# A mixture-of-experts layer on one core: token gathers of the second job on as bf16 matmuls over a three-part split of h2

## The edit

`h2` is split by GpSimd, right after it is made, into three bf16 tiles that add up to it (three casts, two subtractions over 128x2048). The first gather stays as it was. Each later gather writes the selection matrix in bf16 (`S_b`) and multiplies it with each of the three parts: 12 bf16 matmuls in place of 4 float32 ones. TensorE waits for the split before the second job. The tile `GTT` moves to another buffer, since the parts take its place.

```diff
-        GTT = hA[0:96, 0:2 * P].rearrange("p (t c) -> p t c", t=2)
+        h2_part = [hA[:, 1024 * i:1024 * (i + 1)].bitcast(BF16).rearrange("p (t c) -> p t c", t=NT) for i in range(PARTS)]
...
+        GTT = gB[0:96, 4608:4608 + 2 * P].rearrange("p (t c) -> p t c", t=2)
+        h2_rest = gB[:, 0:2048].rearrange("p (t c) -> p t c", t=NT)
...
+        S_b = fB[:, 3952:4016].bitcast(BF16).rearrange("p (t s) -> p t s", t=2)
...
+            pool.wait_ge(S["h2_ready"], 4)
+            rest = h2
+            for i in range(PARTS):
+                last = nc.gpsimd.tensor_copy(h2_part[i], rest)
+                if i == PARTS - 1:
+                    last.then_inc(S["h2_split"], 1)
+                else:
+                    step(last)
+                    step.settle()
+                    step(nc.gpsimd.tensor_tensor(h2_rest, rest, h2_part[i], ALU.subtract))
+                    step.settle()
+                    rest = h2_rest
...
-            def gather_tokens(t):
-                for half in range(2):
-                    last = mm(bank[3][64 * half:64 * half + 64, :], S_j[:, t, :],
-                              h2[:, t, 512 * half:512 * half + 512], start=(t == 0), stop=(t == 1))
+            def gather_tokens(t, whole):
+                sel, parts = (S_j, [h2]) if whole else (S_b, h2_part)
+                for i, part in enumerate(parts):
+                    for half in range(2):
+                        last = mm(bank[3][64 * half:64 * half + 64, :], sel[:, t, :],
+                                  part[:, t, 512 * half:512 * half + 512], start=(t == 0 and i == 0),
+                                  stop=(t == 1 and i == len(parts) - 1))
                 return last
...
-                gather_first(j + 1)
+                gather_first(j + 1, whole=first)
...
-                gather_second()
+                gather_second(whole=first)
...
             job(0, first=True)
             pe.wait_ge(S["job_tables"], 1)
+            pe.wait_ge(S["h2_split"], 1)
...
-            def select_tokens(slots, own):
+            def select_tokens(slots, own, sel):
 
                 for t in range(2):
-                    last = TS(S_j[:, t, :], slots, own[:, t, :], None, ALU.is_equal)
+                    last = TS(sel[:, t, :], slots, own[:, t, :], None, ALU.is_equal)
```

More of the change, by code:

```diff
@@ L261, in layer_kernel @@
         names = """ones_ready zeroed consts cT_in xT_in ctxT_in norm_in small_in sn_in mr late_in bias_in bias_out bias_split
-        down_in down_scaled gates_ready gates_T gates_T_read ranks_read
+        down_in down_scaled gates_ready gates_T gates_T_read ranks_read h2_split
         cs_ready sq_ready sqv_ready sq_part sqp_ready sq_summed rinv_ready rstd_ready xh_ready mod1_used row1_ready modc_ready hl_ready hx_ready
@@ L1187, in acc, with gather_first, gather_second @@
                 return bank[4 + 2 * t + half]
-            def gather_tokens(t):
-                for half in range(2):
-                    last = mm(bank[3][64 * half:64 * half + 64, :], S_j[:, t, :],
-                              h2[:, t, 512 * half:512 * half + 512], start=(t == 0), stop=(t == 1))
+            def gather_tokens(t, whole):
[5 more added lines that the diff above has]
+                                  stop=(t == 1 and i == len(parts) - 1))
                 return last
-            def gather_first(j):
+            def gather_first(j, whole=False):
                 pe.wait_ge(S["s_ready"], j + 1)
-                gather_tokens(0)
-            def gather_second():
-                gather_tokens(1).then_inc(S["gather_done"], 1)
+                gather_tokens(0, whole)
+            def gather_second(whole=False):
+                gather_tokens(1, whole).then_inc(S["gather_done"], 1)
             def gather_turn(j):
@@ L1216, in gates_turn @@
                 last.then_inc(S["gates_T"], 1)
-            gather_first(0)
-            gather_second()
+            gather_first(0, whole=True)
+            gather_second(whole=True)
             gates_turn()
@@ L1750, in xg_copy, with job @@
                               bank[3].rearrange("p (q h s) -> p q h s", q=4, h=2)).then_inc(S["xg_ready"], 1)
-            def job(j):
+            def job(j, first=False):
                 v.wait_ge(S["gather_done"], j + 1)
@@ L1755, in job @@
                 q = v.value_load(int_q(j + 1), min_val=0, max_val=T // SLOTS - 1)
-                select_tokens(slot_q[:, bass.ds(q * (2 * SLOTS), SLOTS)], RT[:, :, bass.ds(e, 1)])
+                select_tokens(slot_q[:, bass.ds(q * (2 * SLOTS), SLOTS)], RT[:, :, bass.ds(e, 1)],
+                              S_j if first else S_b)
                 v.wait_ge(S["moe_used"], NPAIR * j + GPAIR)
@@ L1779, in job @@
                 TT(ysb, bank[2], g2x, ALU.mult).then_inc(S["y_ready"], 1)
-            select_tokens(slot_no[:, 0:SLOTS], RT[:, :, 0:1])
+            select_tokens(slot_no[:, 0:SLOTS], RT[:, :, 0:1], S_j)
             V.tensor_copy(cnt[:, 2, :], b[:, 2, :]).then_inc(S["ranks_read"], 1)
@@ L1802, in _ @@
             v.wait_ge(S["job_tables"], 1)
-            job(0)
+            job(0, first=True)
             with v.Fori(1, NE) as j:
```

## What the kernel has to compute

```python
h2 = modulate(rmsnorm(x, norm2[l]), sh2, sc2).reshape(Bsz * L, D)
# tokens sorted by expert, blocks of one expert each:
def expert_block(args):
    e, toks, wts = args
    xb = h_pad[toks]                       # the gather
    gu = xb @ w_gate_up[e] + b_gate_up[e]
    gate, up = gu[:, :D_FF], gu[:, D_FF:]
    gate = jnp.minimum(gate, SWIGLU_LIMIT)
    up = jnp.clip(up, -SWIGLU_LIMIT, SWIGLU_LIMIT)
    glu = gate * jax.nn.sigmoid(SWIGLU_ALPHA * gate)
    y = ((up + 1.0) * glu) @ w_down[e] + b_down[e]
    return y * wts[:, None]
```

## The kernel as it stood

| | before |
|---|---|
| median of 3 runs | 1281.38 us (1281.26 to 1282.81) |
| the profiled execution | 1281.08 us |
| its span | 1279.3 us |
| TensorE busy | 1211.6 us, 95% |
| VectorE busy | 393.5 us, 31% |
| GpSimd busy | 45.8 us, 4% |
| mean DMA rate | 355 GB/s |

### Its profile

One profiled execution on the slowest core, in us unless ns is written; L12 is line 12 of the kernel. 1 busy time (PEld: TensorE's weight loads), 2 busy tenths in 40 slices (PEclk: granted clock), 3 DMA queues, 4 the chain that ended last, 5 costly groups with the idle time before them and its releaser, 6 DMA issues.

```text
span 1279.3 us, 15326 instructions
## 1 busy us (share of the span) xinstructions
PE 1211.6 (95%) x5832; PEld 506.9 (40%) x5833; DVE 393.5 (31%) x849; ACT 152.7 (12%) x266; POOL 45.8 (4%) x80
## 2 busy tenths in 40 slices
PE   5999999898999999999999999999999999999996
PEld 3435888754333333333333333333333333333332
DVE  4276331737223222232222222222222222322223
ACT  2131211632010000010000000010000001000001
POOL 4000410100000000000000000000000000000000
PEclk9989999999999999999999999999999999999999
DMA  9689423334999689999999999999997899999995
GB/s 320 236 322 377 176 73 120 107 116 163 401 428 427 287 345 431 427 429 429 428 428 429 430 427 429 429 428 428 429 430 306 367 428 430 429 428 427 430 426 209
DMA packets 43320, 454.45 MB, mean 355 GB/s; under 512 B 5832, under 2 KB 7944, under 8 KB 15136
## 3 DMA queue, kind: packets, MB, share of 16 engines
q1 hardware_dynamic: 40688, 447.77, 83.7%
q0 software_dynamic: 2608, 6.35, 1.6%
HBM read 452.64 MB, written 1.46 MB: 355 GB/s over the span
## 4 chain that ended last, share of the span: by engine, by line
PE 61%; DMA 34%; DVE 3%; ACT 1%; issue 1%; SPq 0%; DVEq 0%; ACTq 0%
DMA ring<-in_w_gate_up 34%; PE bank L1270 23%; PE bank L1298 9%; PE bank L853 6%; PE bank L907 5%; PE bank L1191 3%; PE bank L1249 2%; PE bank L1110 2%; PE bank L775 1%; PE bank L1207 1%; PE bank L1285 1%; DMA hA<-in_ctxT 1%; PE bank L806 1%; PE bank L1095 1%; PE bank L1152 1%
## 5 line engine op out<-in xcount | busy, mean ns | idle before, releaser
L1270 PE MATMUL bank<-ring,fB 128*64 128x512 f32 x2176 | 479.8, 594 | 33.1 <-DMA ring<-in_w_gate_up 32.3
L1270 PEld LDWEIGHTS bank<-ring,fB 128*64 128x64 f32 x2176 | 153.0, 137 | 339.9 <-issue 268.1
L1298 PE MATMUL bank<-ring,modrow 128*64 128x512 f32 x1088 | 248.1, 597 | 0.0
L1759 DVE TENSOR_SCALAR fB<-bank 128x512 f32<-128x512 f32 x34 | 23.5, 691 | 428.5 <-PE bank L1270 428.5
L1298 PEld LDWEIGHTS bank<-ring,modrow 128*64 128x64 f32 x1088 | 79.0, 136 | 137.5 <-issue 133.4
L735 ACT ACTIVATE sS<-fB 128x512 f32<-128x512 f32 x34 | 21.4, 631 | 890.7 <-DVE fB L1759 890.7
L1191 PE MATMUL bank<-cB,fB 128*64 128x512 f32 x280 | 75.3, 617 | 1.0 <-DVE fB L1730 1.0
L853 PE MATMUL bank<-hA,ring 128*128 128x512 f32 (+1 forms) x192 | 70.8, 525 | 0.0
L1249 PE MATMUL bank<-modrow,fB 64*128 64x512 f32 x272 | 67.6, 615 | 0.8 <-DVE modrow L1779 0.8
L907 PE MATMUL bank<-ring,hA 128*128 128x256 f32 x256 | 59.5, 394 | 0.1
L1779 DVE TENSOR_TENSOR modrow<-bank,gB 128x512 f32<-128x512 f32 x34 | 23.5, 691 | 98.7 <-PE bank L1298 98.7
(11 more groups left out here) (331 smaller groups left out, 792.6 us busy)
## 6 DMA issues: line engine op xcount, KB each, us to landing
ring<-in_w_gate_up SPq DMA_DIRECT2D x128, 2048.0 KB, 22.2
ring<-in_w_down SPq DMA_DIRECT2D x64, 2048.0 KB, 21.2
ring<-in_w_mod SPq DMA_DIRECT2D x24, 1024.0 KB, 12.5
ring<-in_w_in SPq DMA_DIRECT2D x12, 1024.0 KB, 10.0
ring<-in_w_out SPq DMA_DIRECT2D x4, 1024.0 KB, 8.9
gB<-mod_rows POOLq DMA_DIRECT2D x3, 512.0 KB, 4.9
hA<-in_xT SPq DMA_DIRECT2D x1, 1024.0 KB, 6.6
hA<-in_ctxT SPq DMA_DIRECT2D x1, 1024.0 KB, 10.3
```

Of the source, the lines that this page charges most:

```text
L1270: last = mm(b[64 * half:64 * half + 64, :], xg[:, k, :], w[:, col + 512 * half:col + 512 * half + 512], start=(first and k == 0), stop=(k ...
L1298: last = mm(bank[2][64 * half:64 * half + 64, :], actT[:, q, 64 * hh:64 * hh + 64], pair(GPAIR + hh)[:, q * 1024 + 512 * half:q * 1024 + 5 ...
```

## Timing with the edit

Run time went up by 0.85%.

| | before | after |
|---|---|---|
| median | 1281.54 us (4 runs, 1281.26 to 1282.81) | 1292.55 us (4 runs, 1290.88 to 1295.75) |
| ratio to before | | 1.0085, 95% interval 1.0069 to 1.0102 |
| the profiled execution, its span | 1281.08 us, 1279.3 us | 1292.88 us, 1291.1 us |
| TensorE busy | 1211.6 us | 1207.4 us |
| VectorE busy | 393.5 us | 402.5 us |

The change makes the kernel 11.0 us slower, 0.85%. TensorE is busy for 4 us less, VectorE for 9 us more, although VectorE was given no work. The slices of the page after show where to look: GpSimd has new work in the tenth slice (about 290 to 323 us), and there the clock granted to TensorE falls. In the two lines, each digit is a slice: for POOL (GpSimd) its busy tenths, for PEclk TensorE's granted clock in tenths of full speed.

What follows compares the result with a forecast made beforehand. TensorE and the weight transfers were taken to set the pace in turns, so only six of 33 gathers count: 1.3 us saved, less 0.5 us allowed for the split's overlap with the router, giving 1280.6 us, range 1278.3 to 1283.5.

Steps and rivals of the forecast that it cites:

- the two restarts of the weight stream: At 452 and 994 us: five gathers before them and one after the last weights save 1.3 us, at most 2.6.
- 0.86 and 0.66 had been put down: In a job's gather: half in float32 takes about 0.86 us, its six bf16 matmuls 0.66, so 0.2 less.
- the second half of a gather: In each job: hidden behind VectorE's copy of the transposed activation, which ends at 717.93 as the gather does; nothing won.
- the split would take about 15 us on GpSimd: From 298.5 to 314 us: subtractions 8.5 us, casts some 6; hidden, as TensorE wants the parts only at 341.
- the split's overlap with the router's VectorE operations: At 302 to 312 us, on the path to the first job: 0.5 us allowed for it.
- The way to slower: At the router: GpSimd's long operations hold VectorE's short ones by 4 us, kernel 1284; slower by over 0.2% had 0.12.

## Looking back

### Why the prediction was wrong

The forecast was 1280.6 us, with a range of 1278.3 to 1283.5; the kernel took 1292.55.

The main cause: the split on GpSimd runs beside the router's chain of small VectorE operations and holds them up. That chain lies on the path to the first job, and the jobs pass every microsecond of its delay on to the end: from the first gate-up matmul on the kernel takes 966.2 us, whether that starts at 324.93 us or, with the split moved, at 311.73. From the router's logits to the first gate-up matmul it takes 21.24 us in place of 9.77. Of these 11.5 us more, 8.9 are VectorE operations held until the GpSimd instruction in flight ended, and 2.6 are TensorE at half its clock after a pause of 8.4 us. With the split done later and all else as changed, the kernel took 1279.92 us against 1281.86 before; with the split in place and the gathers put back to float32, 1293.57.

Point by point:

- **That only the gathers ahead of the two restarts of the weight stream (where it had stopped for an expert with two jobs) and the last one count, 0.2 us each, 1.3 us in all: right in which gathers count; that the sum came out to the tenth is in part luck.** From the first gate-up matmul to the end the kernel takes 1.3 us less (967.4 to 966.2), and the same 966.2 with the split moved to a later time. But half a gather went from 1.01 us to 0.77, where 0.86 and 0.66 had been put down, so each of the six gathers saved 0.24 to 0.25 us: 1.00 from the first gate-up matmul to the first restart (140.29 us before, 139.29 after), 0.24 in the job before the second, 0.25 behind the last weights. That makes 1.5. The two stretches that the weight stream paces took 0.15 and 0.06 us longer than before, which leaves 1.3. And six times the 0.2 that were put down is 1.2, not 1.3.
- **That the second half of a gather gains nothing, being hidden behind VectorE's copy: right.** The job period fell by 0.25 us, one half's gain and not two.
- **That the split would take about 15 us on GpSimd and be done long before TensorE needs it: right** (14.1 us, 300.20 to 314.28; the second job begins at about 354 us).
- **That the split's overlap with the router's VectorE operations costs 0.5 us ("I allow 0.5 us for it"): this is the step that failed.** The term was the largest of the sum, about 11.5 us. The overlap had been seen, and that each of those operations lies on the path, but a number was put down that no row carried. The way to slower was named, GpSimd's long operations holding up VectorE's short ones, at 4 us, and slower by over 0.2% had a chance of 0.12. Even those 4 us were less than half. A bound could have been had from rows: two subtractions of about 4 us and three casts of about 2 stand beside a chain of some ten dependent operations, so if each GpSimd instruction can hold one, up to 14 us are at stake.
- **TensorE's clock was not in the sum at all.** A hold on VectorE leaves TensorE without work, for 8.4 us here, and the granted clock fell to 0.50. With TensorE kept busy through the pause by ten more dummy matmuls the clock stayed at 1.00, the stretch from the logits to the first gate-up matmul took 18.47 us in place of 21.24, and the kernel 1290.04 in place of 1292.55 (by the medians alone the 2.5 us are not clear of the noise).

Why VectorE waits is told by which operations waited. The addition that reads PSUM (0.22 us) and the maximum over one SBUF tile (0.29 for two) ran at full pace beside a GpSimd subtraction; the operations of a tile with a scalar, from SBUF to SBUF, and the scan over two SBUF tiles ended with the GpSimd instruction. With the same split in instructions of 256 columns, holds of 2 to 4 us became holds of about 0.5, and the kernel took 1286.04 us. The Trainium skill, "SBUF — State Buffer", section "Who interferes with whom", states a rule for this: VectorE and GpSimd share one pair of ports, it is "an exclusive lock", taken on VectorE's side by `tensor_scalar` and copies in a two-port mode or, against a GpSimd instruction that reads SBUF, by one with two SBUF inputs; the second to come fully blocks until the first is done. The traces agree with it, down to the operations it exempts: all five GpSimd instructions read SBUF, and the addition and the maximum have one SBUF input each. In which mode the held operations ran, no trace shows. Read beside the five GpSimd instructions it would have made the held chain the likely case.

Not all of the difference between the two profiles comes from the change. VectorE's first operation of the router, the addition of the logits' bias, begins at 302.09 us before and at 303.69 after. GpSimd's split begins only at 300.20, when the profile after is already as late, and the code ahead of it does the same. The granted clock tells where the 1.6 us went. A line has a window and its length; the busy us and the count of instructions of TensorE's matmuls, its weight loads, VectorE, ScalarE and GpSimd; then the granted clock, the DMA share and GB/s. The first is from before, the second from after:

```profile
244.00:248.00 4.00, 4.00 (x24) 3.22 (x23) 3.97 (x13) 4.00 (x12) 0.00 (x0) 1.00 0.00 0
244.00:248.00 4.00, 4.00 (x18) 3.77 (x17) 4.00 (x13) 4.00 (x13) 0.00 (x0) 0.55 0.00 0
```

At about 241 us the profile after is still 0.8 us ahead (VectorE's same reciprocal at 240.56 and 241.36). From 244 to 252 us its clock stands at 0.55 and 0.60, in the profile before at 1.00, and at 272 us it is 1.6 behind (273.72 and 272.11). The profile of the kernel with ten more dummy matmuls has the same dip in the same place. In those with the gathers back in float32 and with the split in pieces of 256 columns, the same reciprocal is already 1.1 and 4.4 us later than before, ahead of the split too; what took these was not traced. Why the clock fell in one execution and not in another stays open as well. It is no effect of the split, which had not begun.

### What to carry to other kernels

Work put on an idle GpSimd is not free because GpSimd is idle: look at what VectorE does in the same microseconds, and if that is a chain of short SBUF operations on the critical path, expect each long GpSimd instruction to hold one of them until it ends. Here moving 14 us of such work by 37 us, to where VectorE had nothing urgent, turned a loss of 0.85% into a gain of 0.15%; where it can't be moved, shorter instructions make shorter holds. And where two limits take turns, count only those copies of a saving that fall where the shortened engine sets the pace: here 6 of 33.

### What the runs showed of the hardware

- A VectorE operation of 32 columns with a scalar, 0.24 us alone, took up to 2.0 us beside a GpSimd subtraction, and two in a row up to 4.1. The hold ended with the GpSimd instruction each time, within about 0.2 us. Two of the router's operations ran across the gaps of less than 0.1 us between GpSimd instructions and took 0.23 us.
- GpSimd itself lost nothing to this: its subtraction of 2,048 columns took 4.05 to 4.09 us beside the router's chain and, moved to a later time, beside an almost idle VectorE.
- Cutting the 5 instructions into 40 of 256 columns made the split a third longer, 18.9 us in place of 14.1.
- In the profile after, TensorE paused from about 307.2 to 315.6 us. Its granted clock stood at 1.00 in the window from 304 to 308 us, at 0.66 from 308 to 312 and at 0.50 from 312 to 320, so work done after the pause paid for it: the first gather took 3.68 us in place of 1.94.
- Six bf16 matmuls over three parts took 0.77 us where two float32 ones (four records in the profile) took 1.01, both with the two halves side by side on the array.
